# The second part of the modulation, moved from the attention's last pair of heads into the gate products of the merge

**Trace summary.** One profiled execution on the slowest core, in us unless ns is written; L12 is line 12 of the kernel. 1 busy time (PEld: TensorE's weight loads), 2 busy tenths in 40 slices (PEclk: granted clock), 3 DMA queues, 4 the chain that ended last, 5 costly groups with the idle time before them and its releaser, 6 DMA issues. The chain is left out here.

```text
span 2095.1 us, 29285 instructions
## 1 busy us (share of the span) xinstructions
PE 1834.5 (88%) x11059; PEld 1557.0 (74%) x11060; DVE 999.2 (48%) x2173; ACT 658.4 (31%) x1297; POOL 342.0 (16%) x229
## 2 busy tenths in 40 slices
PE   5879898999999998989997789998978955999990
PEld 2779898989899997977875389998976833444440
DVE  5564647474746657434543511114346753333335
ACT  3444444435253435235543322222121100010114
POOL 0120212121212021211000000000006631222220
PEclk8889899999999999989997989999999966999995
DMA  9301011101011111030213622103134326888765
GB/s 345 119 31 35 21 58 34 55 23 55 23 55 34 55 35 36 33 121 2 75 45 112 242 90 94 51 31 112 41 116 157 121 98 260 284 256 265 220 171 181
DMA packets 65069, 219.66 MB, mean 105 GB/s; under 512 B 8596, under 2 KB 14380, under 8 KB 60852
## 3 DMA queue, kind: packets, MB, share of 16 engines
q1 hardware_dynamic: 57316, 190.20, 25.4%
q0 software_dynamic: 7632, 27.79, 5.4%
HBM read 178.11 MB, written 42.48 MB: 105 GB/s over the span
## 5 line engine op out<-in xcount | busy, mean ns | idle before, releaser
L142 PE MATMUL bk<-hT_high,w_high 128*128 128x352 f32 x840 | 303.2, 361 | 1.1 <-DVE ssq L1175 1.1
L143 PE MATMUL bk<-hT_low,w_high 128*128 128x352 f32 x840 | 279.8, 333 | 0.0
L144 PE MATMUL bk<-hT_high,w_low 128*128 128x352 f32 x840 | 279.4, 333 | 0.0
L2379 PE MATMUL psU<-wgu,xgT 128*128 x400 | 178.3, 599 | 2.3 <-DVE xgT L2447 2.3
L142 PEld LDWEIGHTS bk<-hT_high,w_high 128*128 128x128 f32 x840 | 166.9, 199 | 1.5 <-DVE ssq L1175 1.2
L143 PEld LDWEIGHTS bk<-hT_low,w_high 128*128 128x128 f32 x840 | 166.6, 198 | 0.0
L144 PEld LDWEIGHTS bk<-hT_high,w_low 128*128 128x128 f32 x840 | 165.2, 197 | 0.0
L2379 PEld LDWEIGHTS psU<-wgu,xgT 128*128 128x128 f32 x400 | 76.8, 192 | 99.0 <-issue 99.0
L760 POOL TENSOR_TENSOR w_low<-wraw,w_high 128x1024 fp32r<-128x1024 f32 x33 | 79.4, 2405 | 355.6 <-ACT w_high L599 184.8
L142 PE MATMUL pg<-hT_high,wx_high 128*128 128x352 f32 x384 | 124.8, 325 | 11.8 <-DVE wx_low L1774 11.8
L1774 DVE TENSOR_TENSOR wx_low<-wx,wx_high 128x512 fp32r<-128x512 f32 (+1 forms) x64 | 37.2, 622 | 186.7 <-ACT wx_high L1752 179.9
(11 more groups left out here) (430 smaller groups left out, 4133.7 us busy)
## 6 DMA issues: line engine op xcount, KB each, us to landing
wgu<-in_w_gu SPq DMA_DIRECT2D x16, 2048.0 KB, 9.1
wraw<-in_w_gdn SPq DMA_DIRECT2D x32, 512.0 KB, 3.5
wdn<-in_w_dn SPq DMA_DIRECT2D x16, 1024.0 KB, 13.2
wm<-in_w_mod SPq DMA_DIRECT2D x8, 1024.0 KB, 8.8
tmp_x<-x SPq DMA_DIRECT2D x16, 512.0 KB, 5.4
wx<-in_w_gates SPq DMA_DIRECT2D x32, 256.0 KB, 3.7
wa<-in_w_mod SPq DMA_DIRECT2D x12, 512.0 KB, 5.5
raw<-in_w_mod SPq DMA_DIRECT2D x12, 512.0 KB, 6.3
```

Source lines behind the costliest of these rows:

```text
L142: pe.matmul(out, lh, rh, start=start, stop=False)
L143: pe.matmul(out, lh, rl, start=False, stop=False)
L144: return pe.matmul(out, ll, rh, start=False, stop=stop)
L2379: mm = pe.matmul(psU[b][:, :], xgT[b][:, i, :], c.wgu[:, bass.ds(place, 1), i, :].rearrange("p a c -> p (a c)"), start=(i == 0), stop=(i = ...
```

**Old kernel.**

| | before |
|---|---|
| median of 3 runs | 2091.23 us (2090.72 to 2093.52) |
| the profiled execution: its own time / its span | 2097.2 us / 2095.1 us |
| TensorE busy over the span | 1834.5 us (88%) |
| VectorE, ScalarE busy | 999.2 us (48%), 658.4 us (31%) |
| mean granted TensorE clock, as a share of full speed | 0.926 |

**Reference program.**

```python
mod = jax.nn.silu(c) @ w_mod + b_mod                    # (2, 1024) @ (1024, 6144)
sh1, sc1, gt1, sh2, sc2, gt2 = jnp.split(mod, 6, axis=-1)
h = x * (1 + sc1) + sh1
proj = h @ w_in                                         # mixer A, mixer B (attention), two gates
y_b = band_attention(...)                               # 8 heads, taken as 4 pairs
mix = sigmoid(g_a) * (y_a @ w_up_a) + sigmoid(g_b) * (y_b @ w_up_b)
x = layer_norm(ALPHA * x + (1 + gt1) * (mix @ w_out))
h2 = x * (1 + sc2) + sh2                                # then the experts, and gt2
```

**Patch.** The last pair gets no fill. The modulation now runs in the merge, from gate job 5 on: after each product of 24 matmuls comes one chunk (32 in all), which is four matmuls of 256 columns, one in each lane, for one block of 128 contraction rows. Its weights (512 KB a chunk, laid out anew on the host) come through the two buffers `y_raw`, between the rows of mixer B and those of mixer A. The four sums (one for each quarter) stand in the four banks `pu`, which mixer B's jobs use next, so TensorE waits before these for VectorE to have read all sums. The rows of mixer B are taken one job earlier, the first rows of mixer A later, and the bias rows are loaded in the merge and no longer at the start of the attention.

```diff
 # attention
-                    fill = products(p + 1) if p + 1 < PAIRS else modulation()
+                    fill = products(p + 1) if p + 1 < PAIRS else iter(())
-                rows = d["b_mod"].rearrange("(m j c) -> j m c", m=3, j=4)
-                for j in range(4):
-                    sp.dma_start(mod[32 * j:32 * j + 2, :, :], rows[j, 1:3]...).then_inc(s["bm_in"], 16)
-                        for i in range(MSTEPS):
-                            modulation(i)
-                        for m in (1, 2):
-                            gate_rows(m)
                     sp.wait_ge(s["y_taken"], tile(p, TILES - 1))
                     sp.dma_start(d["yb"][p], yb[p % 2][:, :]).then_inc(s["yb_out"], 16)
-                sp.wait_ge(s["rows_out"], 128)
-                        if p == PAIRS - 1 and i in (5, TILES + 1):
-                            take_mod(0 if i == 5 else 1)
 # merge
+    QUARTER, CHUNKS, M0 = 256, 4 * KD, 5
+        def chunks(j):
+            return range(max(0, NJ * (j - M0)), max(0, min(CHUNKS, NJ * (j + 1 - M0))))
+        def sums_after(j):
+            return [i // KD for i in chunks(j) if i % KD == KD - 1]
         def y_after(j):
-            if 2 <= j < 2 + PAIRS:
-                return [j - 2]
+            if 1 <= j < 1 + PAIRS:
+                return [j - 1]
 # its DMA queue
+                def mod_weights(i):
+                    if i < RAW_Y:
+                        sp.wait_ge(y_split, PAIRS - RAW_Y + i + 1)
+                    else:
+                        sp.wait_ge(m_step, i - RAW_Y + 1)
+                    sp.dma_start(yraw[i % RAW_Y][:, 0:4 * QUARTER], d["w_mod_rows"][i]).then_inc(y_in[i % RAW_Y], 16)
+                for i in range(2):
+                    sp.wait_ge(rows_out[i], 128)
 # TensorE
+                def modulation(i):
+                    k = i % KD
+                    pe.wait_ge(y_in[i % RAW_Y], 16 * (PAIRS // RAW_Y + i // RAW_Y + 1))
+                    for lane in range(4):
+                        mm = pe.matmul(psu[i // KD][32 * lane:32 * lane + 2, 0:QUARTER], c.sc[:, k, :],
+                                       yraw[i % RAW_Y][:, lane * QUARTER:(lane + 1) * QUARTER], start=(k == 0), stop=(k == KD - 1))
+                    mm.then_inc(m_step, 1)
                         next(step).then_inc(g_ready, 1)
+                        if NJ * (j - M0) + n in chunks(j):
+                            modulation(NJ * (j - M0) + n)
+                pe.wait_ge(m_taken, 16)
                 for j in range(B0, JOBS):
 # VectorE, at the end of each job
+                    for g in sums_after(j):
+                        dve.wait_ge(b_in[g % 2], 64 * (g // 2 + 1))
+                        dve.wait_ge(m_step, KD * (g + 1))
+                        for lane in range(4):
+                            lo, sec = 32 * lane, block_of(KD * g, lane) // 2
+                            dve.scalar_tensor_tensor(out=mod[lo:lo + 2, g % 2, :], in0=psu[g][lo:lo + 2, 0:QUARTER],
+                                                     scalar=1.0 if sec in (2, 4, 5) else 0.0, in1=mod[lo:lo + 2, g % 2, :],
+                                                     op0=ALU.add, op1=ALU.add).then_inc(m_taken, 1)
```

More of the change, by code:

```diff
@@ L1237, in phase_attention @@
         num = buf("num", [P, 2, 4])
-        mod = buf("mod2", [P, 2, 512])
-        spare = buf("spare", [P, D])
         sc = [ctx.enter_context(nc.psum_tensor(f"sc{i}", [P, 1024], F32)) for i in range(2)]
@@ L1246, in phase_attention @@
             "pj_ready", "pj_taken", "vt_ready", "vt_taken", "sc_ready", "x_ready", "p_ready", "p_norm", "pt_ready",
[L1247 to L1254, removed]
+            "pt_taken", "y_ready", "y_taken", "chain", "qz")}
         def keys(t):
@@ L1309, in outputs @@
                     sp.dma_start(d["vb_s"][p], v[i][0:SR, TILES - 1, :]).then_inc(s["kv_out"], 16)
[L1311 to L1317, removed]
-                    for j in range(4):
[L1319 to L1328, removed]
-                rows = d["b_mod"].rearrange("(m j c) -> j m c", m=3, j=4)
-                for j in range(4):
-                    sp.dma_start(mod[32 * j:32 * j + 2, :, :], rows[j, 1:3].unsqueeze(0).to_broadcast([2, 2, 512])).then_inc(s["bm_in"], 16)
                 sp.wait_ge(c.toep, 16 * HB)
@@ L1344, in _ @@
                         cache(p + 1)
-                    else:
-                        for i in range(MSTEPS):
-                            modulation(i)
-                        for m in (1, 2):
-                            gate_rows(m)
                     sp.wait_ge(s["y_taken"], tile(p, TILES - 1))
@@ L1558, in _ @@
                             turn_v(p + 1, i - NJ)
-                        last = p == PAIRS - 1
-                        step(1 if last and i >= 2 else 0 if last else FILL)
+                        step(FILL)
                         if i >= 2:
                             values(p, i - 2, NJ * (p + 1) + (i - NJ + 1 if vjob else NJ if p + 1 < PAIRS and i >= 2 * NJ else 0))
-                        step(0 if last else FILL)
+                        step(FILL)
                         if 1 <= i <= TILES:
                             turn(p, i - 1, 0)
-                        step(1 if last and i >= 2 else 0 if last else FILL)
+                        step(FILL)
                         if 1 <= i <= TILES:
                             turn(p, i - 1, 1)
-                        step(0 if last else FILL)
+                        step(FILL)
             @block.vector
@@ L1599, in out @@
                     dve.tensor_copy(yb[p % 2][:, t * P:t * P + r], psy[:, 0:r]).then_inc(s["y_taken"], 1)
[L1601 to L1608, removed]
                 for p in range(PAIRS):
@@ L1651, in phase_merge @@
         gate = [c.mixT, sb(nc, ctx, "gate_b", [P, KD, ROWS])]
+        mod = sb(nc, ctx, "mod2", [P, 2, QUARTER])
         psg = [ctx.enter_context(nc.psum_tensor(f"pg{i}", [P, 512], F32)) for i in range(RG)]
@@ L1655, in phase_merge @@
         y_in = [c.sem(f"x_y{i}") for i in range(RAW_Y)]
+        b_in, rows_out = ([c.sem(f"x_{n}{i}") for i in range(2)] for n in ("b", "rows"))
+        m_step, m_taken = c.sem("x_mstep"), c.sem("x_mtaken")
         w_high, w_split, y_high, y_split, g_ready, g_taken, u_ready, u_taken, mixed = (c.sem("x_" + n) for n in (
@@ L1671, in cols, with block_of, columns @@
             return slice(n * NW, (n + 1) * NW)
+        def chunks(j):
+            return range(max(0, NJ * (j - M0)), max(0, min(CHUNKS, NJ * (j + 1 - M0))))
+        def block_of(i, lane):
+            return 4 + 4 * (i // KD // 2) + lane
+        def columns(i):
+            return slice(i // KD % 2 * QUARTER, (i // KD % 2 + 1) * QUARTER)
+        def sums_after(j):
+            return [i // KD for i in chunks(j) if i % KD == KD - 1]
         def y_after(j):
-            if 2 <= j < 2 + PAIRS:
-                return [j - 2]
+            if 1 <= j < 1 + PAIRS:
+                return [j - 1]
             if B0 <= j < A0:
@@ L1687, in weights, with bias_rows, mod_rows @@
                         sp.dma_start(raw[j % 2][:, half(j, h), :], source(j)[:, half(j, h), :]).then_inc(w_in[j % 2][h], 16)
-                def y_rows(i):
-                    if i >= RAW_Y:
+                def bias_rows(g):
+                    if g >= 2:
+                        sp.wait_ge(rows_out[g % 2], 64 * (g // 2))
+                    for lane in range(4):
+                        row = d["b_mod"].rearrange("(n c) -> n c", c=512)[block_of(KD * g, lane), columns(KD * g)]
+                        sp.dma_start(mod[32 * lane:32 * lane + 2, g % 2, :], row.partition_broadcast(2)).then_inc(b_in[g % 2], 16)
+                def mod_weights(i):
[4 more added lines that the diff above has]
+                    sp.dma_start(yraw[i % RAW_Y][:, 0:4 * QUARTER], d["w_mod_rows"][i]).then_inc(y_in[i % RAW_Y], 16)
+                def mod_rows(g):
+                    out = d["gate_rows"].rearrange("(g s k) c -> g s (k c)", g=4, s=2)
+                    sp.wait_ge(m_taken, 4 * g + 4)
+                    for lane in range(4):
+                        n = block_of(KD * g, lane)
+                        lo = n % 2 * 512 + g % 2 * QUARTER
+                        sp.dma_start(out[ROW_SECTIONS.index(n // 2)][:, lo:lo + QUARTER],
+                                     mod[32 * lane:32 * lane + 2, g % 2, :]).then_inc(rows_out[g % 2], 16)
+                def y_rows(i):
+                    if i >= PAIRS:
+                        if i < PAIRS + RAW_Y:
+                            sp.wait_ge(m_step, CHUNKS - RAW_Y + i - PAIRS + 1)
+                        else:
+                            sp.wait_ge(y_split, i - RAW_Y + 1)
+                    elif i >= RAW_Y:
                         sp.wait_ge(y_split, i - RAW_Y + 1)
@@ L1698, in _ @@
                     y_rows(i)
+                for g in range(2):
+                    bias_rows(g)
+                order = [i for j in range(B0) for i in chunks(j)]
                 for j in range(2, JOBS):
@@ L1701, in _ @@
```

(22 more changed lines are left out.)

**Effect.** New time over old: 1.007, so slower.

The changed kernel is slower: 2107.14 us, median of 4 runs (2101.55 to 2109.76), against 2091.22 us, a ratio of 1.007 with a 95% interval of 1.0053 to 1.0088. A second series gave 2107.42 us against 2091.91 us, 1.0076 (1.0059 to 1.0094). The forecast was 2089.5 us with a range to 2098 us.

The account below looks back on a forecast made before the run. The prediction took TensorE's order to set the pace in the last pair and TensorE to be always busy in the gate jobs. Saving 26.5 us and adding 25 us gave -1.5 us: 2089.5 us, range 2081 to 2098.

Parts of the forecast that it names:

- the eight fill steps between scores and values: Last pair: without these 8 of the 16 steps, 0.97 us each, TensorE saves their full time, 7.8 us.
- TensorE's own order sets the pace: Last pair: TensorE's order sets the pace, and it stands still twice for the modulation's weights.
- that wait as 0.93 us: Last pair, between the two turns: without a fill TensorE waits 0.93 us for ScalarE's copy, so 8 steps give nothing back.
- the waits for weights: Last pair: TensorE's waits for the modulation's weights go, 10.3 + 4.0 = 14.3 us.
- their share at half clock: Last pair: steps and values run at half clock around 1147 to 1153 and 1194 to 1197 give some 3.5 us more.
- early tiles that stay longer at half clock: Last pair: without the fill, early tiles stay longer at half clock, 4 us set against the gain.
- a last pair that stays at 1.2 GHz: Last pair too idle for full clock through six full tiles, about 3 us each; the time ends at 2104 us.
- The change of stage: End of the attention: the store of yb no longer waits for the modulation's sums, 4 us saved.
- The start of the attention: Start of the attention: the bias loads no longer stand there, 1 us saved.
- The cost in the merge: Gate jobs: TensorE is always busy, so each chunk adds its whole 0.68 us, 22 us for 32 chunks.
- going from split to plain matmuls and back: Gate jobs: 0.25 us added per chunk for this switch, beyond 0.43 us for the chunk's width.
- the stop: Mixer B's first job: TensorE waits for VectorE to read the last sum, 3 us, plus 0.5 to 1 us for the clock.

**Why the prediction was wrong.**

The prediction had two sums that nearly cancel, 26.5 us saved and 25 us added. The kernel became 15.5 to 16 us slower, because the modulation's matmuls had cost nothing in the last pair of the attention, and cost 29.8 us in the merge. The changed kernel with the modulation left out takes 2077.6 us, against 2107.4 us with it. That is only 14.3 us under the kernel before, which has the modulation in the last pair. So of the 17 us between forecast and measurement 12 lie in the gain and 5 in the cost, and both err the same way.

- **The step that failed: the eight fill steps between scores and values were to give back their whole 0.97 us each, 7.8 us. They gave back nothing.** The prediction held that TensorE's own order sets the pace. TensorE turns the second head's weights into the PSUM space of the first head's, so it waits there for ScalarE's copy, and the prediction read that wait as 0.93 us. The row (1127.55) is of the third pair's last tile, ahead of the last pair's first scores at 1131.49. There ScalarE has no softmax of a next tile left to do. In seven of the last pair's nine tiles two exponentials of the next tile stand ahead of the copy in ScalarE's program, and without a fill TensorE waits for that copy 1.4 to 2.4 us. A full tile at full clock takes 5.94 us so. With the 16 steps put back on data that is there already, it took 5.93 us, and the program was 14.8 us slower than the kernel before, as the changed kernel is (15.5). With ScalarE's copy moved between the two exponentials instead, and no fill, the tile took 4.91 us and the program 6.0 us less than the changed kernel. The kernel before shows it too. In its second trace one full tile had no wait for weights; it has both steps in it (the lines L1539) and took 5.93 us:

```profile
1172.31 1.35 PE L1494 MATMUL sc<-kT,qT 64*128 64x512 f32 x8
1173.59 0.60 PE L1539 MATMUL pja<-raw,silu_c 128*2 128x512 f32 x2
...
1174.56 1.31 PE L1523 MATMUL psy<-pt,v 128*64 128x128 f32 x20
...
1176.50 0.60 PE L1539 MATMUL pja<-raw,silu_c 128*2 128x512 f32 x2
...
1178.24 1.13 PE L1494 MATMUL sc<-kc,qT 64*128 64x512 f32 x4
```

- **Two chains were equally long.** With both steps TensorE had nearly 5.93 us of work in such a tile, and ScalarE's order asks for 5.94 us without them. "TensorE's order sets the pace" was therefore true of the kernel before, but taking work from TensorE alone could not shorten the tile. It also means that the fill was free only just: a third step would have had no room.
- **What the last pair gained were the waits for weights.** They were read as 14.3 us in the kernel before, and the pair became 13 to 16 us shorter (77.0 and 78.2 us to 62.6 and 64.2 us). The other terms forecast for the pair were 7.8 us for the steps, 3.5 us for their share at half clock and 4 us against it. Their sum, 7.3 us, came out near nothing; no run tells the 3.5 us apart. Of the 26.5 us forecast for the whole side the medians show 14.3 us (9 to 19), and the traces of the kernels before and without the modulation about 18 us.
- **The clock took nothing back on the whole.** The prediction set 4 us for early tiles that stay longer at half clock, and named a last pair that stays at 1.2 GHz as the strongest way to slower. Over the pair the mean granted clock was 0.82 and 0.84 in the two traces of the kernel before, and 0.83 and 0.82 in those of the changed one. Only the place moved. Before, TensorE ran at half clock mainly in the first tiles, up to 1153 us, where it also spent about half of its waiting for weights (6.9 of 14.3 us). In the changed kernel the clock fell again in later, full tiles, and these took 6.3 to 7.1 us instead of 5.94. With the fill on resident data the mean clock was 0.91 in the one trace there is, and the pair took 60.5 us, some 3 us less than the mean of the four traces without a fill. The Trainium skill, "TensorE: Matmul & The Clock Gate", Part 1, describes the low clock as the default that activity releases; the trace agrees with that.
- **The change of stage was right**: 12.0 us to 7.8 us, 4.2 us for a forecast of 4. The start of the attention came 1 to 2 us earlier for a forecast of 1.
- **The cost in the merge was right in kind and 5 us small.** A chunk took 0.74 us by the starts of its neighbours, where 0.68 was forecast. The 0.25 us in it for going from split to plain matmuls and back rested on no row; beyond the 0.43 us for the width, 0.31 us were measured. The gate jobs grew by 25.1 us against the kernel without modulation, 0.78 us a chunk, for a forecast of 22. At mixer B's first job the stop lasted 3.7 us for a forecast of 3, and the half clock behind it cost 1.4 us for a forecast of 0.5 to 1. With the wait for the last sum put where its bank is written, the stop and the half clock were gone and the program 6.0 us faster.
- **What stays open.** From the last projection to the first matmul behind the merge the traces give 12.4 us more for the changed kernel, and 1.5 us less at the start of the attention; the medians differ by 15.5 us. The 4 to 5 us between lie within what single traces scatter, and were not assigned to a stage.

**What to carry to other kernels.**

Before work is moved out of a stage, ask what each engine would wait for if it were gone. The wait that stands next in line is found in the programs of the other engines, and in a tile like those that matter, not in the last one, where the software pipeline (work on the next tile started before this one is done) runs dry. Filler that costs a stage only its waits for data may need its data earlier rather than another place. No run here loaded the weights earlier, but with the same steps on data that was there the pair took 60.5 us and not 77 or 78. The same matmuls were free where they just filled TensorE's wait for another engine, and cost their full time and the switch around them where TensorE was busy all the time.

**What the hardware showed that was not expected.**

A small group of full float32 matmuls put between split products costs more than its own columns. By the starts in the changed kernel's trace (1256.43 to 1257.49 us), the chunk held TensorE 0.55 us, of which 0.43 us were expected for its width: half of the 0.86 us for 512 columns, which run in two passes 0.43 us apart in the kernel before (1179.69 and 1180.12). The steps into and out of it took 0.09 and 0.10 us more than the 0.16 us between two matmuls of a product.
